# A 2-layer decoder step on one core: the first down panel of each MLP part goes by thirds of the tokens

**Trace summary.** One profiled execution on the slowest core, in us unless ns is written; L12 is line 12 of the kernel. 1 busy time (PEld: TensorE's weight loads), 2 busy tenths in 40 slices (PEclk: granted clock), 3 DMA queues, 4 the chain that ended last, 5 costly groups with the idle time before them and its releaser, 6 DMA issues. The chain is left out here.

```text
span 2905.6 us, 49018 instructions
## 1 busy us (share of the span) xinstructions
PE 2821.5 (97%) x19713; PEld 2594.6 (89%) x19713; DVE 1328.1 (46%) x1854; ACT 824.3 (28%) x1679; POOL 731.7 (25%) x449
## 2 busy tenths in 40 slices
PE   7999999999999999999999999998999999999998
PEld 7988889999999999997777777775899999999997
DVE  6423345433333333355656666675543333333334
ACT  5221133200110011125555655566420111001112
POOL 3212112222332232232112120211123322322321
PEclk9999999999999999999999999999999999999999
DMA  5775554233223223334343343434311111111111
GB/s 171 198 171 170 96 39 104 88 96 94 87 89 99 87 87 98 90 117 115 108 129 114 114 136 115 127 99 124 126 44 44 45 50 43 43 51 43 43 50 74
DMA packets 361447, 277.23 MB, mean 95 GB/s; under 512 B 31378, under 2 KB 352914, under 8 KB 359250
## 3 DMA queue, kind: packets, MB, share of 16 engines
q1 hardware_dynamic: 340074, 261.97, 31.5%
q10 hardware_dynamic: 21224, 13.15, 2.7%
HBM read 251.06 MB, written 91.11 MB: 118 GB/s over the span
## 5 line engine op out<-in xcount | busy, mean ns | idle before, releaser
L162 POOL CAST w_hi<-w_raw 128x1024 fp32r<-128x1024 f32 x193 | 206.7, 1071 | 1564.9 <-PE bank L214 898.3
L212 PE MATMUL bank<-p_u_hi,w_hi 128*128 128x352 f32 x1536 | 497.0, 324 | 7.8 <-DVE p_u_lo L2300 6.3
L212 PE MATMUL bank<-x_hi,w_hi 128*128 128x352 f32 x1536 | 495.6, 323 | 1.7 <-PEq L2393 1.7
L213 PE MATMUL bank<-p_u_lo,w_hi 128*128 128x352 f32 x1536 | 492.8, 321 | 0.0
L213 PE MATMUL bank<-x_lo,w_hi 128*128 128x352 f32 x1536 | 492.4, 321 | 0.0
L214 PE MATMUL bank<-p_u_hi,w_lo 128*128 128x352 f32 x1536 | 492.3, 321 | 0.0
L214 PE MATMUL bank<-x_hi,w_lo 128*128 128x352 f32 x1536 | 492.1, 320 | 0.0
L164 POOL TENSOR_TENSOR w_lo<-w_raw,w_hi 128x1024 fp32r<-128x1024 f32 x193 | 467.7, 2423 | 15.4
L2249 ACT ACTIVATE p_u_hi<-p_relu 128x352 fp32r<-128x352 f32 x192 | 95.7, 498 | 1201.3 <-DVE p_relu L2297 1201.3
L2306 DVE TENSOR_TENSOR h<-bank,h 128x352 f32<-128x352 f32 x384 | 198.9, 523 | 462.6 <-PE bank L214 462.6
L2300 DVE TENSOR_TENSOR p_u_lo<-p_relu_sq,p_u_hi 128x352 fp32r<-128x352 f32 x192 | 229.4, 1195 | 182.7 <-ACT p_relu_sq L2250 182.7
(11 more groups left out here) (286 smaller groups left out, 4425.8 us busy)
## 6 DMA issues: line engine op xcount, KB each, us to landing
k_pages<-in_cache_k SPq DMA_DIRECT2D x64, 512.0 KB
w_raw<-in_w_up SPq DMA_DIRECT2D x64, 512.0 KB, 4.1
v_pages<-in_cache_v SPq DMA_DIRECT2D x64, 512.0 KB, 4.7
w_raw<-in_w_down SPq DMA_DIRECT2D x64, 512.0 KB, 3.4
p_pages<-k_pages SPq DMA_DIRECT2D x256, 128.0 KB, 2.4
p_pages<-v_pages SPq DMA_DIRECT2D x256, 128.0 KB, 2.4
w_raw<-in_w_in_a SPq DMA_DIRECT2D x25, 512.0 KB, 4.1
h_spill<-h SPq DMA_DIRECT2D x16, 528.0 KB, 7.1
```

Of the source, the lines that this page charges most:

```text
L162: pool.tensor_copy(m.whi[slot][:, :], m.wraw[slot][:, :]).then_inc(w.hi, 1)
L212: pe.matmul(bank[:, 0:TW], wh, xh, start=(k == 0), stop=False)
L213: pe.matmul(bank[:, 0:TW], wh, xl, start=False, stop=False)
```

**Old kernel.**

| what | value |
|---|---|
| time, median of 3 runs | 2910.01 us (2908.15 to 2912.01) |
| the profiled execution's own time | 2907.71 us |
| span of the profile | 2905.6 us |
| TensorE busy | 2821.5 us, 97% of the span |
| VectorE busy | 1328.1 us, 46% |
| ScalarE busy | 824.3 us, 28% |
| GpSimd busy | 731.7 us, 25% |
| granted TensorE clock, mean | 0.995 of full speed |

**Reference program.**

```python
def rmsnorm(x, g):
    xf = x.astype(jnp.float32)
    y = xf * lax.rsqrt(jnp.mean(xf * xf, axis=-1, keepdims=True) + EPS)
    return (y * g.astype(jnp.float32)).astype(x.dtype)

for l in range(DEPTH):            # DEPTH = 2
    ...
    h = h + mix.astype(h.dtype)
    u = rmsnorm(h, norm_mlp[l]) @ w_up[l]
    h = h + jnp.square(jax.nn.relu(u)) @ w_down[l]
y = rmsnorm(h, norm_final)
```

**Patch.** In each part the first down panel was taken as half 0 for thirds 0, 1, 2 and then half 1 for thirds 0, 1, 2. Now it is taken as third 0 for both halves, third 1 for both halves, third 2 for both halves. Half 1 goes to banks 3 to 5. VectorE adds the tiles in the same new order. In the part that begins the next norm, the low part and the sum of squares of block 0 come after the adds of blocks 0 and 1. The work, the instructions on data and their shapes are the same.

```diff
--- before.py
+++ after.py
@@ -2186,14 +2186,18 @@
             def turn(i, first):
                 for u in range(first, UT):
                     dense_panel(pe, m, w, i * (UT + QD) + (KT + u), u % 2, i * USES_C + (USES_OUT + u))
-                for q in range(QD):
+                pe.wait_ge(w.split, i * (UT + QD) + (KT + UT + 1))
+                for t in range(NT):
+                    pe.wait_ge(w.tile_free[t], i * USES_C + (USES_OUT + UT))
+
+                    pe.wait_ge(u_ready, i * (UT * NT) + ((UT - 1) * NT + t + 1))
+                    for mm in range(2):
+                        dense_tile(pe, m.whi[0], m.wlo[0], UT, mm * P, uhi, ulo, t, m.bank[3 * mm + t]).then_inc(w.tile_ready, 1)
+                for q in range(1, QD):
                     pe.wait_ge(w.split, i * (UT + QD) + (KT + UT + q + 1))
                     for mm in range(2):
                         for t in range(NT):
                             pe.wait_ge(w.tile_free[t], i * USES_C + (USES_OUT + UT + 2 * q + mm))
-                            if q == 0 and mm == 0:
-
-                                pe.wait_ge(u_ready, i * (UT * NT) + ((UT - 1) * NT + t + 1))
                             dense_tile(pe, m.whi[q % 2], m.wlo[q % 2], UT, mm * P, uhi, ulo, t, m.bank[t])\
                                 .then_inc(w.tile_ready, 1)
             turn(0, 1)
@@ -2289,6 +2293,11 @@
             for k in range(HALF + 1, KT):
                 x_low(k)
             dve.wait_ge(s.rs, 1)
+
+            def low(k):
+                dve.wait_ge(after.s.hi, k + 1)
+                dve.tensor_tensor(m.xlo[:, k, :], m.h[:, k, :], f32(m.xhi[:, k, :]), ALU.subtract).then_inc(after.s.x, 1)
+
             def turn(i, ending):
                 for u in range(UT):
                     for t in range(NT):
@@ -2299,16 +2308,22 @@
                         dve.wait_ge(sq_ready, i * (UT * NT) + (n + 1))
                         dve.tensor_tensor(ulo[:, u, toks], sqr[t][:, :], f32(uhi[:, u, toks]), ALU.subtract)\
                             .then_inc(u_ready, 1)
+                for t in range(NT):
+                    for k in range(2):
+                        dve.wait_ge(w.tile_ready, i * TILES_C + (TILES_OUT + UT * NT + 2 * t + k + 1))
+                        ht = m.h[:, k, t * TW:(t + 1) * TW]
+                        dve.tensor_tensor(ht, m.bank[3 * k + t][:, 0:TW], ht, ALU.add).then_inc(w.tile_free[t], 1)
                 for k in range(KT):
-                    for t in range(NT):
+                    for t in range(NT if k >= 2 else 0):
                         dve.wait_ge(w.tile_ready, i * TILES_C + (TILES_OUT + UT * NT + k * NT + t + 1))
                         ht = m.h[:, k, t * TW:(t + 1) * TW]
                         dve.tensor_tensor(ht, m.bank[t][:, 0:TW], ht, ALU.add).then_inc(w.tile_free[t], 1)
-                    if ending:
-                        dve.wait_ge(after.s.hi, k + 1)
-                        dve.tensor_tensor(m.xlo[:, k, :], m.h[:, k, :], f32(m.xhi[:, k, :]), ALU.subtract).then_inc(after.s.x, 1)
+                    if ending and k:
+                        if k == 1:
+                            low(0)
+                            norm_add(dve, m, after.s, 0)
+                        low(k)
                         norm_add(dve, m, after.s, k)
-
             with dve.Fori(0, CH - norm_after) as i:
                 turn(i, False)
             if norm_after:
```

**Forecast.** TensorE was taken to bound both MLPs, with one recurring gap per part. The terms summed as 2910.0 - 9.9 + 1.5 = 2901.6 us, 8 times in 10 between 2899 and 2905.5 us.

**Outcome.** New time over old: 0.9967, so close to no change.

| | before | after |
|---|---|---|
| median time | 2910.84 us (2908.15 to 2917.29, 7 runs) | 2901.32 us (2898.75 to 2907.56, 7 runs) |
| ratio, with 95% interval | | 0.9967 [0.9956, 0.9977] |
| profiled execution | 2907.71 us, span 2905.6 us | 2907.56 us, span 2905.4 us |
| granted TensorE clock, mean | 0.995 | 0.993 |

The changed kernel is 0.33% faster, 9.6 us by the ratio, with an interval from 6.7 to 12.8 us. The two profiled spans are nearly equal all the same, because the execution profiled after the change is the longest of its seven. So the spans can't be compared as a whole; they have to be compared by stages.

A forecast was written before the change was run, and what follows sets the result against it.

The forecast's parts named there:

- One gap per part, 0.62 us, 16 times, 9.9 us: Change from up to down panels, both MLPs: TensorE's wait on the last third's low part goes, saving 16 x 0.62 = 9.9 us.
- The low part comes some 3 us early: Last third's low part: with 7.6 us of tiles ahead instead of 3.8, late by 0.6 us becomes some 3 us early.
- The extra banks cost and bring nothing: First down panel: the extra banks are free there, and the adds keep ahead of the banks' next use; no term.
- What is given back once, 1.5 us: First layer's last part: low parts and sums of blocks 0 and 1 free block 2's bank perhaps 1.5 us late, once.
- The run was put at 6.5 us: First layer's last part: VectorE's low parts and sums of blocks 0 and 1, behind the six adds, take some 6.5 us.
- The strongest way to the other side: Each part: lateness moves to a late-freed bank or instruction fetch, 0.7 us or more; 2912 us; chance of within 0.2%: 0.14.
- a low part of 3.01 us: First layer's last part: one low part in VectorE's run of some 6.5 us is stretched to 3.01 us.

**Why the prediction was right, and which term was too small.**

**The main cause.** The kernel became 0.33% faster because TensorE no longer waits, once in each of the 16 parts of the two MLPs, for the low part (the square less its high part) of the last third of the tokens. That low part is late since VectorE makes it while GpSimd splits a weight panel: 2.54 us in place of 0.53. The new order puts four down tiles of 12 matmuls each (7.6 us) ahead of its first reader in place of two (3.8 us), and a part goes from 92.23 to 91.60 us. That the split is what makes it late was shown with the old order kept: with the split taken two tiles later, the low part took 0.53 us, a part took 91.60 us, and the time fell by 0.33% as well, to 2900.35 us. With both together a part again took 91.60 us, so there is only one wait to gain.

**One gap per part, 0.62 us, 16 times, 9.9 us: right.** The prediction took it from the start of the second matmul behind the gap (593.59 us) against the start at which it was due (592.97), and not from the 0.4 us that the list of waits shows. The parts became 0.63 to 0.65 us shorter, 16 x 0.64 = 10.2 us. The list of waits, 6.3 us in all, would have given under two thirds of it: the wait is counted as idle time between the modelled end of one matmul and the start of the next, while matmuls that follow each other overlap (each 0.32 us long, one every 0.16 us), and the first matmul behind a gap is slower (0.40 us).

**The low part comes some 3 us early: right.** After the change it landed at 595.08 us, 3.4 us ahead of its first matmul, though it still took 2.55 us. The change doesn't shorten the collision, it hides it.

**The extra banks cost and bring nothing: right.** With the further banks alone, in the old order, the kernel took 2911.27 us, ratio 1.0004 [0.9992, 1.0016], and all 16 waits stayed.

**What is given back once, 1.5 us: the right place, but the term was too small.** In the first layer's last part VectorE now makes low parts and sums of squares of two blocks in one run before it frees a bank, and the prediction added 1.5 us for that bank. The lateness alone came to that: TensorE's matmul there started 2.41 us late, where the kernel before already started the same one 0.90 us late, so 1.5 us were added. Some of this agreement is luck. The run was put at 6.5 us and took 6.9, the wait that was already there was not named, and by these rows a run of 6.5 us would have added only 1.1 us. What the sum put at nothing is the clock: behind the wait of 2.24 us TensorE ran at half its clock, 12 matmuls in 3.57 us in place of 1.9, another 1.7 us. The part became 107.45 us long in place of 105.27, though it gained the 0.6 us of the other parts, so the give-back was 2.18 + 0.6 = 2.8 us. With this one part put back in the old order it took 104.96 us, without the wait of 2.24 us and without the drop of the clock; against that the give-back is 2.49 + 0.6 = 3.1 us. So 1.5 us of lateness and 1.7 us of slow matmuls, 3.2 us, stand against 2.8 to 3.1 us measured by stages.

**The sum.** The forecast was -9.9 + 1.5 = -8.4 us from 2910.0. The trace has, in the stages touched, -10.2 + 2.8 = -7.4 us. The times have -9.6 us (-12.8 to -6.7), which holds both. The median of 2901.32 us fell 0.3 us beside the forecast of 2901.6; that is closer than the terms deserve. The 2.2 us between the trace's sum and the centre of the times are within the interval, and no run here explains them.

**The strongest way to the other side,** a lateness that moves on to a bank or to instruction fetch in each part at 0.7 us or more, did not come: the parts are 91.60 us long throughout, and the only late bank is the one above, once.

**Why the profiled execution shows no gain.** Its span is 2905.4 us against 2905.6 us, since it lost 1.86 us before the first MLP and 5.66 us between the two, in code that is the same. Most of the second is one wait of 5.6 us in the out projection for a weight panel that GpSimd split late. GpSimd had itself waited 42.13 us for the load of that panel, where it waited 36.71 us in the kernel before. The other executions of the changed kernel took 2898.75 to 2904.63 us. With the new order and the later split together the profiled execution had no such wait. Why the load landed late in this one stays open.

The Trainium skill, in "SBUF — State Buffer", section "Who interferes with whom", says that a VectorE instruction with two SBUF inputs contends with a GpSimd instruction that reads SBUF, that one with at most one SBUF input outside the two-port modes does not, and that whoever issues first holds the shared ports to its end. The trace agrees on each: before the change the low part (two SBUF inputs) ends at 593.20 us, 0.38 us behind the end of GpSimd's subtraction at 592.82; in the old order with the later split, the add to `h`, with its other input in a bank, keeps its 0.53 us inside such a subtraction; and in the first layer's last part after the change, GpSimd's subtraction from 1244.90 us, issued behind VectorE's low part of 1244.09 us, took 3.29 us in place of 2.4. That low part had itself started inside GpSimd's cast of 1243.79 us, and took 1.84 us in place of 1.26.

**What to carry to other kernels.**

When the busiest engine waits a little once per loop turn, find which instruction of the chain ahead has two durations, and what ran beside it in the slow case. Either more independent work ahead of the reader or a later start of the disturber takes the wait away, and here the second was three lines at 0.9967 against 0.9967 for the reordering. Price the gap by the starts of matmuls and not by the list of waits, and look for the one turn of the loop in which the engine that frees the banks has more to do: collecting its work into one run can cost a wait long enough to drop TensorE's clock as well. Count such a wait against the one that the kernel already has there, and the slow matmuls behind it as a term of their own.

**What the runs showed of the hardware that was not expected.**

- TensorE, busy without a break in the 19 us before at a granted clock of 1.00, ran at 0.50 (1.2 GHz) for about 3.5 us behind one wait of 2.24 us. With that part in the old order, behind waits of 0.39 and 0.74 us, the clock stayed at 1.00. The Trainium skill, in "TensorE: Matmul & The Clock Gate", section "What's actually happening", gives two levels, 1.2 GHz idle and 2.4 GHz busy, set by how busy the engine has been; the 0.50 and the 1.00 above agree.
- A plain copy on VectorE with a single SBUF input (`squares<-square`, 128x1056 float32) is stretched beside GpSimd's subtraction too. Before the change it took 0.70 us; here it started at 1245.86 us, inside that subtraction, which ended at 1248.19, and took 2.90 us, to 1248.76. The two low parts of that run took 1.84 and 1.25 us, so this copy was the longest instruction in the run of 6.9 us, where the forecast had a low part of 3.01 us.
